# Setup of a decoder block: where the sum over c is formed, the order of the w_ada loads, and when the first x tiles are loaded

**Profiler page.** The page is one execution under the profiler, slowest core; times in us unless marked ns, Lnnn a source line. Parts: engine busy times, 40 slices in busy tenths (PEclk is TensorE's granted clock), DMA queues, the critical chain, the costliest instruction groups (busy, mean ns, idle before and its releaser), DMA issues.

```text
span 4085.1 us, 70782 instructions; the slowest of 8 cores (4051.0 to 4085.1 us)
## 1 busy us (share of the span) xinstructions
PE 3278.6 (80%) x22808; PEld 2100.4 (51%) x22808; DVE 2079.0 (51%) x5397; ACT 1409.9 (35%) x2762; POOL 1160.7 (28%) x1320
## 2 busy tenths in 40 slices
PE   3737785788888875655989989989899899898998
PEld 1223332344444434654656656666566566565665
DVE  0035661344444432363674875866757858668400
ACT  0025542334444433544233332332333323323322
POOL 0001101222222220000434434444344344343433
PEclk9859996989999986776999999999999999999999
DMA  7558846542424235322978878968788789787897
GB/s 198 168 112 159 157 89 101 90 83 58 83 62 83 62 78 130 107 85 78 294 236 269 287 240 278 291 223 282 247 270 281 239 272 298 225 274 253 272 310 258
DMA packets 236021, 774.49 MB, mean 190 GB/s; under 512 B 39937, under 2 KB 52353, under 8 KB 223378
## 3 DMA queue, kind: packets, MB, share of 16 engines
q1 hardware_dynamic: 133906, 399.15, 32.5%
q10 hardware_dynamic: 81408, 284.72, 19.7%
q0 software_dynamic: 20352, 86.09, 13.4%
HBM read 818.21 MB, written 104.86 MB: 226 GB/s over the span
## 4 chain that ended last, share of the span: by engine, by line
PE 46%; DVE 21%; DMA 15%; ACT 6%; issue 6%; POOL 4%; SPq 1%; DVEq 0%; another core or an unknown queue 0%; ACTq 0%; POOLq 0%
PE P L1758 14%; PE P L1779 14%; DMA xin<-xpre 6%; PE P L893 4%; PE P L1395 3%; PE P L1424 3%; DMA dbuf<-scr_down 2%; DMA wbuf<-w_ada 2%; DVE R L1526 2%; DMA R<-scr_sc 2%; DVE iu L1472 2%; DVE iu L1460 2%; DVE R L1464 2%; PE P L437 1%; PE P L918 1%
## 5 line engine op out<-in xcount | busy, mean ns | idle before, releaser
L1740 POOL TENSOR_TENSOR Wb<-Ab,G 128x256 bf16<-128x256 bf16 x1024 | 867.5, 848 | 1326.8 <-ACT Ab L1708 1308.6
L1758 PE MATMUL P<-h2b,dbuf 128*128 128x256 bf16 x8192 | 1084.9, 276 | 66.5 <-ACT Ab L1708 41.4
L1779 PE MATMUL P<-ubuf,Wb 128*128 128x512 bf16 x4096 | 1074.9, 385 | 55.5 <-DMA ubuf<-scr_up 31.4
L1758 PEld LDWEIGHTS P<-h2b,dbuf 128*128 128x128 bf16 x8192 | 810.9, 99 | 400.7 <-issue 93.7
L1708 ACT ACTIVATE Ab<-P 128x256 bf16<-128x256 f32 x1024 | 390.6, 383 | 1334.7 <-PE P L1758 1309.1
L1779 PEld LDWEIGHTS P<-ubuf,Wb 128*128 128x128 bf16 x4096 | 386.8, 100 | 331.3 <-issue 82.5
L1556 DVE TENSOR_TENSOR p2oh<-iota_b,idxR 128x1024 bf16<-128x1024 bf16 x256 | 403.3, 1575 | 0.0
L1555 DVE TENSOR_TENSOR p1w<-iotaX,idxR 128x1024 bf16<-128x1024 bf16 x256 | 178.9, 699 | 383.1 <-PE P L1395 363.5
L1313 ACT ACTIVATE G<-P 128x512 bf16<-128x512 f32 x512 | 303.8, 593 | 49.4 <-PE P L1395 49.0
L1395 PE MATMUL P<-p2oh,p1w 128*128 128x128 bf16 x2048 | 222.8, 235 | 71.3 <-ACT G L1313 71.3
L1395 PEld LDWEIGHTS P<-p2oh,p1w 128*128 128x128 bf16 x2048 | 195.9, 149 | 88.3 <-issue 83.0
(11 more groups left out here) (274 smaller groups left out, 4112.2 us busy)
## 6 DMA issues: line engine op xcount, KB each, us to landing
ubuf<-scr_up ACTq DMA_DIRECT2D x512, 512.0 KB, 5.4
dbuf<-scr_down SPq DMA_DIRECT2D x512, 512.0 KB, 5.1
scr_down<-downT POOLq DMA_DIRECT2D x32, 1024.0 KB, 13.8
scr_up<-up POOLq DMA_DIRECT2D x32, 1024.0 KB, 19.4
xin<-xpre SPq DMA_DIRECT2D x48, 512.0 KB, 22.2
scr_sc<-sc SPq DMA_DIRECT2D x16, 1024.0 KB, 5.0
R<-scr_sc SPq DMA_DIRECT2D x16, 1024.0 KB, 9.5
wbuf<-w_ada ACTq DMA_DIRECT2D x6, 2048.0 KB, 10.8
```

Of the source, the lines that this page charges most:

```text
L1740: e.tensor_tensor(out=Wb[n % NSL][:], in0=Ab[n % NSA][:], in1=Gb[T % 2][:, i2, :], op=ALU.mult).then_inc(x_W, 1)
L1758: ins = e.matmul(Aps[n % 2], lhsT=dbuf[blk % NBUF][:, j, ch, :], rhs=h2b[T % 2][:, ch, :], start=(ch == 0), stop=(ch == 7))
L1779: ins = e.matmul(W01[tt][:, hf * 512:(hf + 1) * 512], lhsT=Wb[m % NSL][:, tt * 128:(tt + 1) * 128], rhs=ubuf[blk % NBUF][:, j, hf * 512:(h ...
```

**Starting point.**

| | us |
|---|---|
| median of 3 runs | 4081.06 |
| lowest and highest run | 4078.4, 4359.52 |
| the profiled execution, its time | 4086.66 |
| its span on the slowest core (core 4) | 4085.1 |
| spans of the 8 cores | 4051.0 to 4085.1 |
| TensorE busy, of the span | 3278.6 (80%) |
| VectorE busy, of the span | 2079.0 (51%) |
| HBM traffic over the span | 226 GB/s |

**Task.**

```python
silu_c = jax.nn.silu(c)                                   # c: (2, 1024)
mod = jnp.einsum('bd,de->be', silu_c, w_ada[l]) + b_ada[l]  # w_ada: (1024, 6144)
shift1, scale1, gate1, shift2, scale2, gate2 = jnp.split(mod, 6, axis=-1)
h = modulate(rms_norm(x, norm1_w[l]), shift1, scale1)     # x: (2, 8192, 1024)
proj = jnp.einsum('btd,de->bte', h, w_in[l])
... # gated linear attention (its state runs over the whole sequence), spatial gating
x = x + gate1[:, None, :] * y
h2 = modulate(rms_norm(x, norm2_w[l]), shift2, scale2)
x = x + gate2[:, None, :] * peer(h2, ...)
```

**Change tried.** The sum over c moves from TensorE to VectorE: for each chunk eight instructions form, in each partition, the sum of eight products, and TensorE then adds over the partitions by a product with ones, as columns for five of the vectors (four one-column matmuls for each chunk) and as a broadcast row for gate1. The bias comes as columns from the host (`b_adaC`). There are three `wbuf`; w_ada comes first on both queues; the other loads, the scaling of `wk`, and that of `w_out` are interleaved with the chunks; the first six x tiles are loaded at the end of the setup, into buffers that no longer share memory with it. `b_adaC` is `b_ada` reshaped to 128 x 48 on the host.

```diff
@@ -151,13 +152,13 @@
-    scB = alloc("scB", [128, 8, 128], F32)
...
-    modB = alloc("modB", [128, 6 * D], F32)
-    wbuf = [alloc("wbuf%d" % i, [128, 8, 512], F32) for i in range(2)]
-    bb = [alloc("bb%d" % i, [128, 512], F32) for i in range(2)]
+    badaC = alloc("badaC", [128, 6, 8], F32)
+    gate1B = alloc("gate1B", [128, D], F32)
+    acc = [alloc("acc%d" % i, [128, 512], F32) for i in range(2)]
+    wbuf = [alloc("wbuf%d" % i, [128, 8, 512], F32) for i in range(3)]
...
@@ -166,7 +167,6 @@
-    xin = [alloc("xin%d" % i, [128, D], F32) for i in range(NX)]
...
@@ -185,6 +185,7 @@
     wkS = alloc("wkS", [128, 8, 512], BF16)
     walr4S = alloc("walr4S", [128, 8, 128], BF16)
+    xin = [alloc("xin%d" % i, [128, D], F32) for i in range(NX)]
...
@@ -304,58 +305,64 @@
         d_wkf = sem("d_wkf")
         fold_pe = sem("fold_pe")
         fold_dve = sem("fold_dve")
-        d_wada = [sem("d_wada%d" % i) for i in range(2)]
-        d_bada = [sem("d_bada%d" % i) for i in range(2)]
+        d_wada = [sem("d_wada%d" % i) for i in range(3)]
+        d_bada = sem("d_bada")
         d_wo = sem("d_wo")
         sig_done = sem("sig_done")
-        scB_done = sem("scB_done")
+        ada_acc = sem("ada_acc")
+        ada_done = sem("ada_done")
         ada_mm = sem("ada_mm")
-        modB_done = sem("modB_done")
-        colT_mm = sem("colT_mm")
+        gate1_done = sem("gate1_done")
         cols_done = sem("cols_done")
         woutg_done = sem("woutg_done")
 
-        COLSRC = ((1, 0), (0, D), (3, 3 * D), (2, 4 * D), (4, 5 * D))
-
         def iota(e, out, pattern, base, cm):
             return e.iota(out, pattern=pattern, base=base, channel_multiplier=cm, allow_small_or_imprecise_dtypes=True)
 
+        def load_wada(e, g):
+            if g >= 3:
+                e.wait_ge(ada_done, g - 2)
+            e.dma_start(out=wbuf[g % 3][:], in_=wada_v[:, :, g * 512:(g + 1) * 512]).then_inc(d_wada[g % 3], 16)
+
         def sp_setup(e):
             e.dma_start(out=cT[:], in_=cT_d[:, :]).then_inc(d_cT, 16)
+            load_wada(e, 0)
+            load_wada(e, 2)
+            e.dma_start(out=badaC[:], in_=badac_d.rearrange("p (k c) -> p k c", k=6)).then_inc(d_small, 16)
+            e.dma_start(out=colv[:], in_=colv_d[:, :, :]).then_inc(d_small, 16)
             e.dma_start(out=flags[:], in_=flags_d[:, :]).then_inc(d_small, 16)
-            e.dma_start(out=colv[:], in_=colv_d[:, :, :]).then_inc(d_small, 16)
+            e.dma_start(out=gate1B[:], in_=bada_d[0:1, 2 * D:3 * D].to_broadcast([128, D])).then_inc(d_bada, 16)
+            load_wada(e, 4)
+            e.dma_start(out=wk_f[:], in_=win_v[:, :, OK_:OK_ + 512]).then_inc(d_wkf, 16)
+            e.dma_start(out=walr4_f[:], in_=walr4_d.rearrange("(c p) e -> p c e", p=128)).then_inc(d_wkf, 16)
+            e.dma_start(out=wup4[:], in_=wup4_d[:, :]).then_inc(d_wkf, 16)
+            e.dma_start(out=nbalC[:], in_=balc_d[:, :]).then_inc(d_wkf, 16)
+            load_wada(e, 6)
+            e.dma_start(out=wo_tmp[:], in_=wout_v[:, 0:4, :]).then_inc(d_wo, 16)
+            load_wada(e, 8)
+            load_wada(e, 10)
+            e.wait_ge(woutg_done, 1)
+            e.dma_start(out=wo_tmp[:], in_=wout_v[:, 4:8, :]).then_inc(d_wo, 16)
             e.dma_start(out=Bsgu[:], in_=sgub_d[:, :]).then_inc(d_small, 16)
             e.dma_start(out=wup_f[0:16, :], in_=wup_d[:, :]).then_inc(d_small, 16)
             e.dma_start(out=wup_f[16:17, :], in_=balpha_d[:, :]).then_inc(d_small, 16)
+            for n in range(NX):
+                e.dma_start(out=xin[n][:], in_=xpre[n * 128:(n + 1) * 128, :]).then_inc(q_x[n], 16)
+            end_phase(e, 1)
+
+        def act_setup(e):
+            load_wada(e, 1)
+            e.wait_ge(d_cT, 16)
+            e.activation(out=sigc[:], in_=cT[:], func=AF.Sigmoid).then_inc(sig_done, 1)
+            load_wada(e, 3)
+            load_wada(e, 5)
+            load_wada(e, 7)
             e.dma_start(out=sgu_tmp[:], in_=sguw_d.rearrange("g j i -> j g i")).then_inc(d_sgu, 16)
-            e.dma_start(out=wup4[:], in_=wup4_d[:, :]).then_inc(d_wkf, 16)
-            e.dma_start(out=nbalC[:], in_=balc_d[:, :]).then_inc(d_wkf, 16)
-            e.dma_start(out=walr4_f[:], in_=walr4_d.rearrange("(c p) e -> p c e", p=128)).then_inc(d_wkf, 16)
-            e.dma_start(out=wk_f[:], in_=win_v[:, :, OK_:OK_ + 512]).then_inc(d_wkf, 16)
-            for g in range(0, 12, 2):
-                if g >= 2:
-                    e.wait_ge(ada_mm, g - 1)
-                    e.wait_ge(modB_done, g - 1)
-                e.dma_start(out=wbuf[0][:], in_=wada_v[:, :, g * 512:(g + 1) * 512]).then_inc(d_wada[0], 16)
-                e.dma_start(out=bb[0][:], in_=bada_d[0:1, g * 512:(g + 1) * 512].to_broadcast([128, 512])).then_inc(d_bada[0], 16)
-            for hf in range(2):
-                if hf:
-                    e.wait_ge(woutg_done, 1)
-                e.dma_start(out=wo_tmp[:], in_=wout_v[:, hf * 4:(hf + 1) * 4, :]).then_inc(d_wo, 16)
-            end_phase(e, 1)
-
-        def act_setup(e):
+            load_wada(e, 9)
+            load_wada(e, 11)
             e.dma_start(out=gnwB[:], in_=rowv_d[1:2, :].to_broadcast([128, D])).then_inc(d_row, 16)
             e.dma_start(out=lnwB[:], in_=rowv_d[2:3, :].to_broadcast([128, D])).then_inc(d_row, 16)
             e.dma_start(out=lnbB[:], in_=rowv_d[3:4, :].to_broadcast([128, D])).then_inc(d_row, 16)
-            e.wait_ge(d_cT, 16)
-            e.activation(out=sigc[:], in_=cT[:], func=AF.Sigmoid).then_inc(sig_done, 1)
-            for g in range(1, 12, 2):
-                if g >= 2:
-                    e.wait_ge(ada_mm, g - 1)
-                    e.wait_ge(modB_done, g - 1)
-                e.dma_start(out=wbuf[1][:], in_=wada_v[:, :, g * 512:(g + 1) * 512]).then_inc(d_wada[1], 16)
-                e.dma_start(out=bb[1][:], in_=bada_d[0:1, g * 512:(g + 1) * 512].to_broadcast([128, 512])).then_inc(d_bada[1], 16)
             e.wait_ge(d_row, 48)
             end_phase(e, 1)
 
@@ -363,7 +370,7 @@
             iota(e, iota_f[:], [[1, 128]], 0, 0).then_inc(cnst_pool, 1)
             iota(e, pid[:], [[0, 1]], 0, 1).then_inc(cnst_pool, 1)
             iota(e, tmpA[:], [[1, 128]], 0, -1).then_inc(cnst_pool, 1)
-            e.memset(ones_f[:], 1.0)
+            e.memset(ones_f[:], 1.0).then_inc(cnst_pool, 1)
             e.memset(neghalf[:], -0.5)
             for ch in range(8):
                 e.dma_start(out=wv[:, ch, :], in_=win_v[:, ch, OV:OV + 1024]).then_inc(d_wkv, 16)
@@ -371,7 +378,7 @@
             end_phase(e, 1)
 
         def dve_setup(e):
-            e.wait_ge(cnst_pool, 3)
+            e.wait_ge(cnst_pool, 4)
             e.tensor_single_scalar(out=ident_f[:], in_=tmpA[:], scalar=0.0, op=ALU.is_equal).then_inc(cnst_dve, 1)
             e.tensor_single_scalar(out=cj[:], in_=pid[:], scalar=64.0, op=ALU.is_ge).then_inc(cnst_dve, 1)
             e.tensor_single_scalar(out=maskS[:], in_=tmpA[:], scalar=0.0, op=ALU.is_ge).then_inc(cnst_dve, 1)
@@ -389,68 +396,106 @@
             e.wait_ge(sig_done, 1)
             e.tensor_tensor(out=sigc[:], in0=sigc[:], in1=cT[:], op=ALU.mult).then_inc(cnst_dve, 1)
             e.wait_ge(cnst_dve, 7)
-            e.tensor_copy(out=scB[:], in_=sigc[:].unsqueeze(2).to_broadcast([128, 8, 128])).then_inc(scB_done, 1)
-            e.wait_ge(d_sgu, 16)
-            e.tensor_tensor(out=WsT[:], in0=sgu_tmp[:], in1=maskS[:].unsqueeze(1).to_broadcast([128, 8, 128]), op=ALU.mult)
-            for g in range(12):
-                e.wait_ge(ada_mm, g + 1)
-                e.wait_ge(d_bada[g % 2], 16 * (g // 2 + 1))
-                e.tensor_tensor(out=modB[:, g * 512:(g + 1) * 512], in0=PA, in1=bb[g % 2][:], op=ALU.add).then_inc(modB_done, 1)
-            for n, (dst, _) in enumerate(COLSRC):
-                for ch in range(8):
-                    e.wait_ge(colT_mm, 8 * n + ch + 1)
-                    e.tensor_copy(out=cols[:, dst, ch:ch + 1], in_=PB[:, 0:1]).then_inc(cols_done, 1)
-            e.wait_ge(cols_done, 40)
-            e.wait_ge(d_small, 80)
-            for di, ci in ((0, 0), (2, 1)):
-                e.scalar_tensor_tensor(out=cols[:, di, :], in0=cols[:, di, :], scalar=1.0, in1=colv[:, ci, :], op0=ALU.add, op1=ALU.mult).then_inc(cols_done, 1)
+            seq = 0
+
+            def accumulate(g, seq):
+                e.wait_ge(d_wada[g % 3], 16 * (g // 3 + 1))
+                if g >= 2:
+                    e.wait_ge(ada_mm, g - 1)
+                e.tensor_scalar(out=acc[g % 2][:], in0=wbuf[g % 3][:, 0, :], scalar1=sigc[:, 0:1], scalar2=None, op0=ALU.mult).then_inc(ada_acc, 1)
+                seq += 1
+                for ch in range(1, 8):
+                    e.wait_ge(ada_acc, seq)
+                    ins = e.scalar_tensor_tensor(out=acc[g % 2][:], in0=wbuf[g % 3][:, ch, :], scalar=sigc[:, ch:ch + 1], in1=acc[g % 2][:],
+                                                 op0=ALU.mult, op1=ALU.add)
+                    if ch < 7:
+                        ins.then_inc(ada_acc, 1)
 ```

(130 more changed lines are left out.)

**Effect.** Run time went down by 2.4%.

| | before | after |
|---|---|---|
| runs, us | 4078.4, 4081.06 | 3974.49, 3976.1, 3983.94, 3985.21 |
| ratio, 95% interval | | 0.9755, 0.9727 to 0.9784 |
| profiled execution, its time, us | 4086.66 | 3974.49 |
| span of its slowest core, us | 4085.1 | 3972.9 |
| mean granted clock of the cores | 0.905 to 0.909 | 0.919 to 0.925 |

A forecast was written before the change was run, and what follows sets the result against it. The prediction took the setup to be bound by turns of waiting, not one engine. Setup end at 163 instead of 250 us saves 87, the x wait about 4: 91 off 4081 gives 3990 us, range 3960 to 4025.

The forecast's parts named there:

- the transfers' rate: Setup loads: 12 MB in the first 55 us, then 27 MB at 263 GB/s in 103 us, ending at 150 to 158 us.
- VectorE's 96 products: Setup: 12 x 8 products of 128x512 at 0.745 us each, 72 us, less than the transfers need.
- The rival in which they take over 1 us each and bound the setup: Setup: 96 dependent VectorE products bound it, ending near 190 us, time 4017 us; 0.37 was given to within 2%.
- The tail: End of setup: VectorE's last chunk and half of w_out, about 12 us, partly overlapping the last loads.
- The first x tiles: Start of prefix: of the 8.5 us wait for x about 4 saved, since four squares still run in series.
- The prefix behind it only moved forward: Prefix after the setup: paced by its own transfers, it should merely move forward.
- The rival of 4170 us: Expert stage, bound by TensorE: the half clock falls there instead of the setup, 4170 us; 0.04 for slower by over 2%.

**Why the prediction had the cause right, and which step failed.**

The forecast was 3990 us, 3960 to 4025, and the measured 3980 lies in it; 91 us were expected and 100 came. The main cause was named: the setup had been turns of waiting in which the DMA engines stood still, and it became one stretch as long as its transfers. The changed kernel keeps them busy 0.98 to 1.02 of the time from 20 to 140 us (0.59 to 0.86 before, from 20 to 180 us, and nothing moved from 180 to 220 us), and its setup ends at 150.0 us instead of 247.7, which is 98 of the 100 us. The step that failed is the size of one term, the time of the transfers.

- **The step that failed: the transfers' rate.** I took 27 MB at 263 GB/s, the best stretch of the kernel before, and put the end of the setup at 163 us. That stretch had the DMA engines at 0.86, so its rate was not that of engines that are always busy. With them full the rate was 309 and 314 GB/s, and the first 60 us moved 14.8 MB (20 us at 214 GB/s and 40 at 262), not 12. By 140 us 39.7 MB had been moved, which the forecast had by 150 to 158. The setup ended 13 us earlier than forecast, more than the 9 us by which the whole forecast was short: the 4 us that the forecast gave to the early x tiles are not shown to have come, so part of that nearness is two errors against each other. The mechanism stands: with the measured figures, 14.8 MB in 60 us and the rest of 39 MB at 309 GB/s, the same sum ends the transfers at 138 us.
- **VectorE's 96 products.** Priced at 0.745 us from an instruction of the same shape that reads float32 and writes bfloat16; 84 take 0.751 us and 12, without a sum, 0.484, together 69 us for 72 forecast. The rival in which they take over 1 us each and bound the setup did not come.
- **The tail.** 12 us of VectorE's work behind the last chunk were forecast, partly hidden behind other loads; 14 us passed between the last chunk's landing (136.2, the median of the cores) and the end of the setup.
- **The first x tiles.** 4 us were to be saved. The wait for the first tile did go from the chain, but VectorE's clearing of two buffers, 3.5 and 1.8 us, now ends last in its place, and with those loads put back at the start of the prefix that stage took 399.4 us instead of 394.9 and ended only 2 us later, within what such profiles differ by. It is not shown that this part brought anything.
- **The prefix behind it only moved forward**, as forecast: 397.7 us long before and 394.9 after.
- **The clock.** The rival of 4170 us wanted the low clock to move from the setup to the expert stage. It did not: from 2000 to 3000 us TensorE was granted 0.96 in both kernels, as these windows of before and after show (granted clock, DMA share and GB/s are the last three).

```profile
2000.00:3000.00 1000.00, 902.38 (x6604) 619.88 (x6602) 705.71 (x1924) 331.50 (x756) 414.57 (x469) 0.96 0.81 263
```

```profile
2000.00:3000.00 1000.00, 889.77 (x6395) 615.64 (x6515) 684.34 (x1938) 323.70 (x740) 407.90 (x472) 0.96 0.80 262
```

What the forecast did not say is which part brings what, and my first theory afterwards, that taking the serial work away behind the last chunk was the main thing, fell. Call the schedule what takes that work away: the vectors formed as columns chunk by chunk, the fold and the scaling of `wk` and `w_out` between the chunks, the bias as columns, the first x tiles loaded in the setup. This is the end of the setup with that schedule in place and the three other parts (the sum on VectorE, a third `wbuf`, w_ada ahead of the other loads) there or not, each from one profile:

| beside the schedule | setup ends, us |
|---|---|
| (the kernel before, without the schedule) | 247.7 |
| nothing | 205.8 |
| sum on VectorE | 180.6 |
| third buffer | 177.9 |
| w_ada first | 184.9 |
| VectorE and third buffer | 159.8 |
| VectorE and w_ada first | 157.9 |
| third buffer and w_ada first (cores 0 to 3) | 158.7 |
| all three | 150.0 |

The schedule alone is worth 42 us. Of the three others each brings 21 to 28 us as the first, 18 to 27 as the second and 8 to 10 as the last. Any two of them come near the end that the transfers set, and the third can then bring little; each lessens in its own way the time in which loads wait for a buffer or an engine waits for a load. What is left, 150 us, is the landing of the last chunk at 136 and 14 us. The steps of 8 to 10 us are small, but no core of the changed kernel ends its setup later than 153.4 us and no core used for the rows with two parts ends it before 154.8. Undoing parts singly made each look small; the rest, 56 us, is theirs together. And moving the transposes alone behind the next chunk in the kernel before ended the setup at 207.8 us, nearly as early as the whole schedule without the other three. Between these two kernels the time behind the last chunk fell from 46 to 17 us and the last chunk came 27 us later (188.5 us instead of 161.6): what the schedule took from the tail came back as waiting between the chunks. The three parts without the schedule were not tried, so that they need it is not shown.

One more thing is in the schedule. The bias came as twelve broadcast rows, 3.1 MB, and comes now as one vector's row and columns, 0.5 MB. At 309 GB/s the 2.6 MB are 8 us, an estimate; no run has that part alone.

**What to carry to other kernels.**

Divide a stretch's rate by its DMA share before using it as the rate of a full stretch, and do it over a long stretch and all cores. Over 60 to 140 us and all eight cores the kernel before gives 302 GB/s in this way, and 299 to 315 came. A single core's 100 to 140 us give anything from 259 to 319 (306 on the core that I used), and 20 to 60 us give only 251, where the changed kernel, too, had less, 258 to 280. Where a change makes a stage as long as its transfers, single undoings understate every part; undo several together, or add them one at a time from the other end. Work moved from a tail into a stream of loads is only gone if the loads need not wait for it; otherwise it comes back as a later last load, 188.5 us instead of 161.6 here.

**What the runs showed of the hardware that was not expected.**

**The rate with all eight cores loading.** 309 and 314 GB/s were held for 80 us on the core shown, 299 to 315 on all. The Trainium skill gives about 358 GB/s for each core when both cores of a pair stream ("HBM Reference", "Specifications (TRN2)"). The measured rate stays 12 to 17% below that with the DMA engines busy 0.93 to 0.99 of the time; whether the engines, the descriptors or the memory set it, no run here shows.

**The latency of one load rose while the whole got faster.** A 2 MB chunk took 10.8 and 10.9 us from issue to landing before (medians of the two queues), and 21.4 and 23.6 after. The third buffer alone does not do this: with three buffers but w_ada behind the other loads, the sum on VectorE, it was 12.4 to 16.5 us on the eight cores, and with two buffers and w_ada first 9.2 to 16.3. It took both, so that chunks were queued early and shared the DMA engines with the other loads; that this sharing is the reason is argued, not shown.

**A granted clock of 1.00 beside slow instructions.** The fold's 64 weight loads, float32, 128x128, take these times (min/median/max ns) in the kernel before (core 4, granted clock over these 13.8 us 0.50), the changed kernel (core 6, 1.00) and the changed kernel with the sum on TensorE (core 0, 0.73):

```profile
L450 PEld LDWEIGHTS P<-cols,wk_f x64: 288/333/333, 213.7 to 227.1; 128*128 128x128 f32 x64
```

```profile
L493 PEld LDWEIGHTS P<-cols,wk_f x64: 333/333/333, 92.9 to 106.3; 128*128 128x128 f32 x64
```

```profile
L499 PEld LDWEIGHTS P<-cols,wk_f x64: 192/192/333, 106.2 to 115.6; 128*128 128x128 f32 x64
```

In the changed kernel TensorE had been busy 5.5 of 40 and 14.6 of 40 us in the windows before 100 us, the column reads 1.00, and the instructions are as slow as at 0.50: the 64 take 13.4 us in both. With the sum on TensorE, behind 32 busy us of 40, most take 192 ns on this core and all 64 take 9.4 us, at a reading of 0.73; on the other cores of that run the median is 193 to 333 ns. So after an idle start the column does not tell the speed of the engine, the instructions' times do. The higher mean clock after the change, 0.919 to 0.925, is in part this reading, and no gain in time goes with it outside the setup.
